# Fourier stage of a diffusion block: the order in which the evictions of Y walk k1 and k2

## The edit

Both evictions of Y walk their elements in another order. Before, the inner loop was k2 (128 elements) and the outer one k1 (2). After, the inner loop is k1 (2 elements) and the outer one k2 (128). Source and destination change alike, so the same values go to the same places. Before, an instruction read PSUM element by element in a row and wrote bf16 elements 64 bytes apart. After, it reads two PSUM elements 512 bytes apart, then the next two, and writes two neighbouring bf16 elements and then the next two 64 bytes on. For the mirrored rows both directions are reversed in the destination, before and after.

```diff
-    Y_V = [Y[:, g, :].rearrange("p (k r) -> p r k", r=32) for g in range(4)]
+    Y_V = [Y[:, g, :].rearrange("p (k r) -> p k r", r=32) for g in range(4)]
...
             q.wait_ge("f_cc", ev + 1)
-            src = ps[5 + 2 * (ev % 2)][:, 0:128 * k].rearrange("p (i c) -> p i c", c=128)
-            dst = Y_V[g][:, 32 - k1 - k + 1:32 - k1 + 1, :][:, ::-1, ::-1]
+            src = ps[5 + 2 * (ev % 2)][:, 0:128 * k].rearrange("p (i c) -> p c i", c=128)
+            dst = Y_V[g][:, :, 32 - k1 - k + 1:32 - k1 + 1][:, ::-1, ::-1]
             e.activation(out=dst, in_=src, func=AF.Copy, scale=YSCALE).then_inc(*inc("f_ya"))
...
-            src = ps[4 + 2 * (ev % 2)][:, 0:128 * k].rearrange("p (i c) -> p i c", c=128)
+            src = ps[4 + 2 * (ev % 2)][:, 0:128 * k].rearrange("p (i c) -> p c i", c=128)
             k1 = units[u][0]
-            dst = Y_V[g][:, k1:units[u][-1] + 1:16 if u == 0 else 1, :]
+            dst = Y_V[g][:, :, k1:units[u][-1] + 1:16 if u == 0 else 1]
             e.tensor_scalar(out=dst, in0=src, scalar1=YSCALE, scalar2=None, op0=ALU.mult).then_inc(*inc("f_yd"))
```

## The program it belongs to

```python
def fourier_mix(u):
    b, n, _ = u.shape                       # n = 4096 positions
    uf = u.astype(jnp.float32).reshape(b, n, FOURIER_GROUPS, FOURIER_GROUP_DIM)   # 4 groups of 128
    y = jnp.fft.fft2(uf, axes=(1, 3), norm="ortho").real
    return y.reshape(b, n, FOURIER_WIDTH).astype(u.dtype)

def merge_mixers(z_f, z_y, z_g, lru_h, w_f, w_r, w_o):
    f = fourier_mix(z_f) @ w_f
    r = (lru_h.astype(z_y.dtype) * jax.nn.gelu(z_y)) @ w_r
    g_f, g_r = jnp.split(jax.nn.sigmoid(z_g), 2, axis=-1)
    return (g_f * f + g_r * r) @ w_o
```

## Baseline

| What | Value |
|---|---|
| median of 3 runs | 2656.01 us (2652.58 to 2956.92) |
| profiled execution, span of its slowest core (4) | 2661.4 us |
| spans of all 8 cores in it | 2636.3 to 2661.4 us |
| TensorE, matmuls busy | 2309.7 us, 87% of the span |
| DVE, ACT, POOL busy | 1330.8, 1164.3, 967.7 us |
| second half of the Fourier stage on core 4 | 268.6 to 330.4 us of the span |
| line 645 (ACT, mirrored rows of Y) | 32 instructions |
| line 693 (DVE, direct rows of Y) | 36 instructions |

### One profiled run, no edit

One profiled execution on the slowest core, in us unless ns is written; L12 is line 12 of the kernel. 1 busy time (PEld: TensorE's weight loads), 2 busy tenths in 40 slices (PEclk: granted clock), 3 DMA queues, 4 the chain that ended last, 5 costly groups with the idle time before them and its releaser, 6 DMA issues.

```text
span 2661.4 us, 37115 instructions; the slowest of 8 cores (2636.3 to 2661.4 us)
## 1 busy us (share of the span) xinstructions
PE 2309.7 (87%) x11524; PEld 1086.7 (41%) x11736; DVE 1330.8 (50%) x1785; ACT 1164.3 (44%) x1951; POOL 967.7 (36%) x1241
## 2 busy tenths in 40 slices
PE   2683589888899847999889999998998999999895
PEld 1441334333344313555434444443443444444342
DVE  2674757887888875777712222221442222222234
ACT  2565878887888861445422222221111222222111
POOL 1000022221222100222447766675225777766322
PEclk9896899999999978999989999999999999999998
DMA  9546299998765359899724343436863443433784
GB/s 180 143 135 187 59 182 151 156 146 143 127 123 115 83 103 298 258 269 281 224 70 109 93 109 97 112 96 211 275 218 102 110 111 94 108 92 93 227 276 131
DMA packets 285902, 405.62 MB, mean 152 GB/s; under 512 B 72048, under 2 KB 197872, under 8 KB 285456
## 3 DMA queue, kind: packets, MB, share of 16 engines
q1 hardware_dynamic: 188800, 277.28, 37.2%
q0 software_dynamic: 96912, 125.97, 24.4%
HBM read 285.23 MB, written 114.96 MB: 150 GB/s over the span
## 4 chain that ended last, share of the span: by engine, by line
PE 52%; SPq 3%; DMA 2%; issue 2%; DVE 1%; POOL 1%; ACT 1%; DVEq 0%; ACTq 0%; POOLq 0%
PE ps L1557 21%; PE ps L1598 11%; PE ps L1577 9%; PE ps L1263 4%; PE ps L1254 4%; SPq L1509 3%; PE ps L1247 2%; PE ps L1273 1%; DMA UT<-U 1%; DMA GG<-gate_s 1%; POOL PB L1740 1%; DMA RB<-r_s 0%; DMA PB<-P 0%; POOL out L1754 0%; DVE U L1667 0%
## 5 line engine op out<-in xcount | busy, mean ns | idle before, releaser
L1557 PE MATMUL ps<-H,rgn 128*128 128x512 bf16 (+1 forms) x3435 | 633.4, 343 | 25.4 <-DVE U L1667 17.3
L1557 PEld LDWEIGHTS ps<-H,rgn 128*128 128x128 bf16 x3520 | 302.6, 98 | 372.0 <-issue 36.8
L1728 POOL TENSOR_TENSOR DG<-I,FCQ 128x2048 bf16<-128x2048 bf16 x88 | 318.9, 3632 | 306.8 <-PE ps L1577 303.2
L1667 DVE CAST U<-ps 128x512 bf16<-128x512 f32 (+1 forms) x220 | 127.5, 597 | 502.0 <-PE ps L1557 302.0
L1624 ACT ACTIVATE U<-ps 128x512 bf16<-128x512 f32 (+1 forms) x220 | 110.6, 524 | 554.9 <-PE ps L1557 319.0
L1740 POOL DMA_DIRECT2D PB<-P x704 | 345.8, 500 | 14.1 <-DVE P L1710 8.4
L1577 PE MATMUL ps<-UT,DG 128*128 128x512 bf16 x1408 | 325.0, 388 | 13.3 <-DMA UT<-U 12.1
L1710 DVE SCALAR_TENSOR_TENSOR P<-ps,FBQ,GTG 128x512 bf16<-128x512 f32 x176 | 131.9, 750 | 221.6 <-PE ps L1577 212.2
L1577 PEld LDWEIGHTS ps<-UT,DG 128*128 128x128 bf16 x1408 | 134.1, 98 | 183.9 <-issue 21.3
L1654 ACT ACTIVATE GTG<-ps,FBQ 128x512 f32<-128x512 f32 x176 | 120.7, 687 | 189.4 <-DVE P L1710 140.1
L1355 POOL DMA_DIRECT2D x_s<-XQ x128 | 66.3, 530 | 334.2 <-DVE XQ L1338 332.5
(11 more groups left out here) (175 smaller groups left out, 3400.6 us busy)
## 6 DMA issues: line engine op xcount, KB each, us to landing
UT<-U SPq DMA_DIRECT2D x704, 70.1 KB, 2.1
gate_s<-GR SPq DMA_DIRECT2D x128, 256.0 KB, 8.2
GG<-gate_s SPq DMA_DIRECT2D x64, 512.0 KB, 5.8
rgn<-wu_s SPq DMA_DIRECT2D x44, 512.0 KB, 5.1
PB<-P POOLq DMA_DIRECT2D x704, 32.0 KB, 2.0
rgn<-wd_s SPq DMA_DIRECT2D x40, 512.0 KB, 6.0
wdh<-wd_s SPq DMA_DIRECT2D x40, 512.0 KB, 6.2
XA<-x SPq DMA_DIRECT2D x8, 2048.0 KB, 11.5
```

The costliest lines, as they stand in the source:

```text
L1557: ins = e.matmul(o, lhsT=w[:, kc, (c % 2) * 128:(c % 2) * 128 + 128], rhs=rhs, start=kc == 0, stop=kc == 7)
L1667: return e.tensor_copy(out=dst, in_=src)
L1728: e.tensor_tensor(out=DG[d % 3][:], in0=I32[:].unsqueeze(1).broadcast_to([128, 64, 32]), in1=FCQ[:, 2 * (s % 22) + wi, :].unsqueeze(2).bro ...
```

## Measured

About level: a run takes 0.49% less time than it did.

| | before | changed |
|---|---|---|
| median of the runs (11 each) | 2658.61 us | 2650.33 us |
| ratio of the changed kernel to before, 95% interval | | 0.9951 (0.9929 to 0.9973) |
| slowest core of the profiled execution | 2661.4 us (core 4) | 2649.9 us (core 6) |
| second half of the Fourier stage, mean of the 8 cores | 63.6 us | 46.4 us |

The ratio says 13 us of 2656, by its interval 7 to 19: a small gain that is clear of the noise and well within 2%. The last row is the distance from the first matmul of line 595 to the first matmul of the next stage (line 803), worked out for each core; it runs from 63.2 to 64.0 us before and from 45.1 to 47.7 after.

A forecast was written before the change was run, and what follows sets the result against it. ACT was taken to bound the second half of the Fourier stage, its scattered writes costing most. Gains of 1, 3 and 9.4 us made 13.4, cut to 13 for handovers: 2656 to 2643 us, range 2633 to 2660.

The forecast's parts named there:

- The price of a pair: Evictions of Y: a pair costs one place, its second element nearly free; 256 elements take 0.64 us on ACT, 0.57 on DVE.
- rival 1: Evictions of Y: pairs write at the full rate, 0.25 us, TensorE becomes the bound; about 17 us gained, 2639 us; chance 0.22.
- the odd start: DVE's direct pairs start at an odd k1, across a 4-byte boundary; ACT's mirrored pairs start at an even one.
- rival 2: Evictions of Y: only ACT gains, DVE keeps 1.14 us; about 10 us gained, 2646 us; chance 0.13.
- The near row of the trace: ACT's 128x128 evictions: reading PSUM at every second element takes 465 ns against 451 in a row, 0.1 ns an element.
- the far bound: PSUM read of the evictions: at most a stepped write's price, 4.4 to 5.0 ns an element, on top.
- The pace of 1.13 us: ACT's step, copy 0.49 plus mirrored eviction 0.64 us, down from 1.76; steps 17 to 31 gain 9.4 us.
- Nothing at the start of the context work and at 1.2 GHz: Steps 7 and 8 and three steps at 1.2 GHz: TensorE's own 1.7 us is the bound, 0 us gained.
- The six scan steps: Steps 11 to 16, with scans on DVE: 1.60 to 1.76 us a step becomes 1.13; 3 us gained.
- Nothing in steps 32 to 35: End of the half stage, one k1 alone, form unchanged: 0 us gained.
- rival 3: ACT's 28 mirrored evictions: the stepped PSUM read makes them slower, likelier by 17 us, 2673 us; chance 0.08.
- rival 4: Evictions of Y: the order does nothing, 2-byte writes cost the same wherever they go; 0 us, 2656 us; chance 0.15.

The follow-up runs named there:

- e2: Against the kernel before, only DVE's direct evictions walk in pairs, ACT keeps its old walk; second half of the stage 62.1 us, ratio 0.9989.
- e1: Against the kernel before, only ACT's mirrored evictions walk in pairs, DVE keeps its old walk; second half of the stage 52.0 us, ratio 0.9957.

## Afterwards

### Why the prediction came out right, and where a step missed

- **ACT is the bound of this half stage, and what it gains goes straight to the end.** Right: e2 alone moves the stage by 1.5 us, e1 by 11.6, and the mean core follows the stage.
- **The price of a pair.** This is the term that was mis-sized. I put a pair at the price of one place on both engines, 0.57 us on DVE and 0.64 on ACT. DVE has just that: two back to back take 1.27 us with 0.72 for one, 0.55 each, except for k1 = 7 and 8, which I had not singled out and which stay at the old price. ACT's pairs run as fast as a contiguous write (385 ns, with 385 in a row), which was rival 1. So the likeliest case described one engine and rival 1 the other. The remark on the odd start told the two engines apart, but rival 2, made from it, left DVE's pairs at 1.14 us, and they cost 0.55: a pair across a word is visited once and not twice.
- **The read costs nothing.** Right, and now shown for the jump of 512 bytes itself: 421 against 423 ns. The near row of the trace was a better guide than the far bound.
- **The pace of 1.13 us.** It is 1.04 from step 21 on: ACT is no longer the bound, TensorE with the gaps between its products is, and from step 17 to step 21 DVE, at 1.14 us a step (295.77 to 300.32). So the 14 steps gave 9.7 us where 14 of the forecast's give 8.8; the dear unit hides a part of the miss.
- **Nothing at the start of the context work and at 1.2 GHz.** The wait of TensorE went from 3.37 to 3.70 us and the three slow steps stayed; from the context work to DVE's step 11, 10.85 us became 10.11, so 0.7 for 0. The six scan steps behind it gave 3.4 for 3.
- **Nothing in steps 32 to 35.** The end gave 1.5 us, of which 0.6 is the last of the 15 steps. The other 0.9 was put at nothing: the form of these steps is unchanged, but before, they stood behind ACT's backlog of long evictions (its record of step 31 lasted 1.72 us, now 0.39).
- **The whole.** 17 us in the stage against 13 forecast, and 13 us in the ratio, as forecast. That the last two agree is luck: the sum was 4 us short in the stage, the slowest core of the changed kernel happens to keep some 3 us less than the mean one, which no step of the forecast had, and the interval of the ratio (7 to 19 us) holds both 13 and 17. Rival 2 (DVE gains nothing), rival 3 (slower) and rival 4 (nothing) fall.

### What to carry to other kernels

Before a transposing eviction is written, follow its walk and count the visits to a 16-byte line that leave a 4-byte word half written; here each cost 4 to 5 ns beyond the first 64 or so, and two bf16 that fill one aligned word cost none of it, while the same pair one element further on does. Put the step on the PSUM side, where it was free for ACT and DVE. And size a faster engine by who is next: here it was TensorE at 0.88 us a step, and after that a 4.8 us piece of other work in the middle of DVE's row. Giving it to a quiet engine brought 2.3 us, and 4.8 once the work that waits for it stood late enough.

### What the runs showed of the hardware that I had not expected

- Reading PSUM with a jump of 512 bytes back and forth at each element is as fast as reading it in a row, on ACT (383 and 385 ns for 256 elements) and on DVE (421 and 423).
- A bf16 pair in an aligned word is written as fast as a contiguous run (425 against 423 ns on DVE for 256 elements, pairs 32 bytes apart; on ACT 385 with pairs 64 bytes apart and 432 with 32, against 381 to 385), and writing every second bf16 nearly so on DVE (438 ns; 457 on ACT), although each of its words is left half written.
- Whole 4-byte words 32 bytes apart do cost something, 617 against 424 ns for 256 on DVE and 635 against 384 on ACT.
- A GpSimd multiply or add of 128 x 2048 f32 took 4.5 us, about twice DVE's 2.29.
